# Eighteen pairs of the second convolution FFN computed as seven block products

### Which function is being tuned?

```python
def _causal_dwconv(a, w, bias):          # a: (B, S, F); w: (3, F)
    ap = jnp.pad(a, ((0, 0), (CONV_WIDTH - 1, 0), (0, 0)))
    y = bias
    for k in range(CONV_WIDTH):
        y = y + ap[:, k:k + s] * w[k]
    return y

def _conv_ffn(h, w_up, conv_w, conv_b, w_down):     # FFN 0 and 1
    a, v = jnp.split(h @ w_up, 2, axis=-1)
    a = _causal_dwconv(a, conv_w, conv_b)
    return (jax.nn.silu(a) * v) @ w_down

# FFN 2 and 3, the second block:
x = x + (jax.nn.silu(h @ w_gate[l]) * (h @ w_up[l])) @ w_down[l]
```

### Which lines change?

FFN 1 gets the seven-product form for 18 of its 22 pairs: the last 7 of its first half and all 11 of its second (`STD[FFN1]` = 4 standard pairs at the start). Its own sums of the activation are made from H1H and H1L during the four standard pairs: VectorE adds high and low back together (`UB`, four instructions of 128x1024), makes four differences (`UV`) and their low parts (`UL`), ScalarE their high parts (`UH`). Three of the seven products read H1H and H1L directly. The signs differ from FFN 2 and 3: the weight sums of FFN 1 are differences where those add. All four weight sums stand on VectorE. The gate tile is put together in place in PSUM (`PS<-PS,KEPT1`), then convolved as before. In VectorE's order `rest_low`, the low parts of S4 and S3 for the next pair, moves from before this addition to behind it, ahead of the convolution; ScalarE takes the silu of pair s in the round of pair s+1. A new site "X" is used in turn with "W".

```diff
--- before.py
+++ after.py
-STD = 5
+STD = {FFN1: 4, FFN2: 5, FFN3: 5}
+FACTORS = {1: (((0, 1), (5,), (8,), ()), ((2,), (6,), (9,), ()), ((3,), (7,), (10,), ()), ((4,), (), (11,), ())),
...
-PAIRS = [t for t in range(FFN2, NTILE) if seven(t) and (t - FFN2) % 2 == 0]
+PAIRS = [t for t in range(FFN1, NTILE) if seven(t) and (t - FFN1) % 2 == 0]
+CONV = sum(1 for t in PAIRS if t < FFN2)
...
+                other = "X" if f0 == FFN1 else "G" if jj == n and not half else "H"
+                out[f0 + 30 * half + 2 * jj] = "W" if jj % 2 and other != "G" else other
...
+            def moving(m, k):
+                if f > 1:
+                    return (X[:, 1024 * m + 256 * k:1024 * m + 256 * k + 256] for X in (c.TH, c.TL))
+                if m in (0, 3, 4):
+                    return (part_of(X, k + (4 if m else 0), m // 4) for X in (c.H1H, c.H1L))
+                o = 1024 * {1: 0, 2: 1, 5: 2, 6: 3}[m] + 256 * k
+                return (X[:, o:o + 256] for X in (c.UH, c.UL))
...
+    def conv_factors_high(some):
+        for m in some:
+            q.wait_ge(c.uv, (5, 7, 8, 6)[m])
+            act(c.UH[:, 1024 * m:1024 * m + 1024], c.UV[:, 1024 * m:1024 * m + 1024]).then_inc(c.uh, 1)
...
+    def convolved(f, t, j):
+        q.wait_ge(*c.first_out(f, j))
+        act(c.Y[f][j % HC % 2][:, :], PS[BANK[t]][:, :], ACT.Identity,
+            scale=c.cols("ffn_conv_w", f * 66 + 44 + j), bias=c.cols("ffn_conv_b", f * 22 + j)).then_inc(c.ya, 1)
...
     def seven_kept(f, t0, j):
-        more, past = seven(t + 2), j % HC and seven(t - 2)
+        more, past, first = seven(t + 2), j % HC and seven(t - 2), j == STD[t0]
         if past:
             last_kept(f, t - 2)
-        if more:
+        if past and f < 2:
+            silu(f, j - 1)
+        if more and not first:
             weights_high(s + 1)
         q.wait_ge(c.prod, 5 * s + 1)
-        q.wait_ge(c.sa, 22 * (f - 2) + j)
-        act(c.KEPT1[:, 0:256], E[:, 256:512]).then_inc(c.kept, 1)
-        if past:
+        q.wait_ge(*c.first_out(f, j - 1))
+        act(c.KEPT1[f][:, 0:256], E[:, 256:512]).then_inc(c.kept, 1)
+        if past or first:
             gated_high(f, t0, j - 1)
+        if first:
+            rest_high(s)
+            weights_high(s + 1)
...
-        q.wait_ge(c.sa, 22 * (f - 2) + j + 1)
-        act(SI[:, :], SI[:, :], ACT.Silu).then_inc(c.si, 1)
+        if f < 2:
+            convolved(f, t, j)
+        else:
+            silu(f, j)
         if not more:
             last_kept(f, t)
+            if f < 2:
+                silu(f, j)
...
+    def conv_factors(some):
+        B = c.UB[:, :].rearrange("p (h k n t) -> p h k n t", h=2, k=4, n=2)
+        T = [c.UV[:, 1024 * m:1024 * m + 1024].rearrange("p (k t) -> p k t", k=4) for m in range(4)]
+        sums = {4: (0, B[:, 0, :, 1, :], B[:, 0, :, 0, :]), 5: (3, B[:, 1, :, 1, :], B[:, 0, :, 1, :]),
+                6: (1, B[:, 1, :, 1, :], T[0]), 7: (2, B[:, 1, :, 0, :], T[1])}
+        for n in some:
+            if n < 4:
+                tt(c.UB[:, 1024 * n:1024 * n + 1024], H, L, ALU.add).then_inc(c.uv, 1)
+            elif n < 8:
+                tt(T[m], a, b, ALU.subtract).then_inc(c.uv, 1)
+            else:
+                tt(c.UL[:, o:o + 1024], c.UV[:, o:o + 1024], c.UH[:, o:o + 1024].bitcast(F32), ALU.subtract
+                   ).then_inc(c.ul, 1)
...
     def seven_out(f, t0, j):
             second_low(s + 1)
-            rest_low(s + 1)
+            if f > 1:
+                rest_low(s + 1)
...
-        q.wait_ge(c.gl, 22 * f + j - 1 if j % HC > 1 else 0)
-        tt(SI[:, :], D[:, :], c.KEPT1[:, :], ALU.subtract).then_inc(c.sa, 1)
+        if f > 1:
+            q.wait_ge(c.gl, 22 * f + j - 1 if j % HC > 1 else 0)
+            tt(SI[:, :], D[:, :], c.KEPT1[f][:, :], ALU.subtract).then_inc(c.sa, 1)
+        else:
+            tt(D[:, :], D[:, :], c.KEPT1[f][:, :], ALU.add).then_inc(c.c1, 1)
+            if more:
+                rest_low(s + 1)
+            convolve(f, j, D)
```

More of the change, by code:

```diff
@@ L330, in sites @@
     out = {}
-    for f0 in (FFN2, FFN3):
+    for f0, n in STD.items():
         for half in range(2):
-            for jj in range(0 if half else STD, HC):
-                first = jj == STD and not half
-                out[f0 + 30 * half + 2 * jj] = "G" if first else "H" if jj % 2 == 0 else "W"
+            for jj in range(0 if half else n, HC):
+                other = "X" if f0 == FFN1 else "G" if jj == n and not half else "H"
+                out[f0 + 30 * half + 2 * jj] = "W" if jj % 2 and other != "G" else other
     return [out[t] for t in PAIRS]
@@ L535, in site @@
         t, x = PAIRS[s], SITE[s]
-        f0 = FFN3 if t >= FFN3 else FFN2
+        f0 = max(f for f in STD if f <= t)
         pairs = [p + 1 for p, y in zip(PAIRS, SITE) if p < t and y == x]
@@ L1440, in ffn @@
                     factors_high(f, {1: (0, 3, 4), 2: (5, 6)}.get(jj, ()))
-                if f > 1:
-                    if follow is not None:
-                        second_high(follow)
-                    gated_high(f, t0, j)
-                    if follow is not None:
-                        rest_high(follow)
-                    continue
-                q.wait_ge(c.gm, n)
-                if half and jj == 0:
-                    q.wait_ge(c.mm, mm_at(t0 + 29))
-                act(chunk(c.GH[f], jj), SI[:, :]).then_inc(c.gh, 1)
+                elif f == 1:
+                    conv_factors_high({2: (3,)}.get(jj, ()))
+                if follow is not None:
+                    second_high(follow)
+                else:
+                    gated_high(f, t0, j)
             if half:
@@ L1467, in ffn @@
                     split_x(n, gains, mm_at(t0 + 51))
-            if f > 1 and not half:
+            if f and not half:
                 second_high(PAIRS.index(t0 + 30))
@@ L2069, in gated_low, with convolve @@
            ).then_inc(c.gl, 1)
+    def convolve(f, j, P):
+        n, Y = 22 * f + j + 1, c.Y[f][j % HC % 2]
+        w = [c.cols("ffn_conv_w", f * 66 + 22 * x + j) for x in range(3)]
+        q.wait_ge(c.ya, n)
+        step(stt(Y[:, 1:512], P[:, 0:511], w[1], Y[:, 1:512], ALU.mult, ALU.add))
+        stt(Y[:, 2:512], P[:, 0:510], w[0], Y[:, 2:512], ALU.mult, ALU.add).then_inc(c.yc, 1)
     def seven_out(f, t0, j):
@@ L2100, in seven_out, with made_here @@
             gated_low(f, j)
+    def made_here(f, some):
+        if f > 1:
+            factors(f, some)
+        else:
+            conv_factors(some)
     def ffn(f, t0, v=None, gate=None, gains=None):
@@ L2159, in ffn @@
                 prep(t + 2)
-                if f > 1 and not half and n == 6:
+                if f and not half and n == 6:
                     first_sum(PAIRS.index(t0 + 30))
@@ L2163, in ffn @@
                     weights_low(PAIRS.index(t0 + 30))
-                elif f > 1 and not half and n == 7:
+                elif f and not half and n == 7:
                     third_sum(PAIRS.index(t0 + 30))
@@ L2168, in ffn @@
                 residual(RES[t0] + 8 * half, n, t, gate)
-                if f > 1 and not half and n == 7:
+                if f and not half and n == 7:
                     second_low(PAIRS.index(t0 + 30))
@@ L2515, in pool_program @@
                 tt(dst, dst, tp, ALU.add).then_inc(c.rq, 1)
-        for n in range(STD):
+        for n in range(STD[FFN2]):
             SI = c.SI[2][n % HC % 2][:, :]
```

116 lines of the change are left out of this document (71 added, 45 removed).

### Where does the old version spend its time?

One profiled execution on the slowest core, in us unless ns is written; L12 is line 12 of the kernel. 1 busy time (PEld: TensorE's weight loads), 2 busy tenths in 40 slices (PEclk: granted clock), 3 DMA queues, 4 the chain that ended last, 5 costly groups with the idle time before them and its releaser, 6 DMA issues.

```text
span 2608.2 us, 36367 instructions
## 1 busy us (share of the span) xinstructions
PE 2594.2 (99%) x15101; PEld 2172.1 (83%) x15101; DVE 1603.5 (61%) x2485; ACT 1125.5 (43%) x1702; POOL 69.9 (3%) x53
## 2 busy tenths in 40 slices
PE   9999999999999999999999999999999999999998
PEld 5788888978888888888888877898998877898997
DVE  7877777634444446643444666784874566784883
ACT  2343233543434344432334465552553466553553
POOL 0000000000000000000000010000000011000000
PEclk9999999999999999999999999999999999999999
DMA  9345745132222121222223211223233211223222
GB/s 407 133 182 207 281 193 196 71 118 67 80 81 82 69 78 66 97 104 92 97 101 116 81 65 61 102 93 110 98 105 122 97 49 65 97 99 119 84 99 86
DMA packets 46758, 296.75 MB, mean 114 GB/s; under 512 B 5121, under 2 KB 7297, under 8 KB 17410
## 3 DMA queue, kind: packets, MB, share of 16 engines
q1 hardware_dynamic: 46592, 294.42, 30.6%
q10 hardware_dynamic: 2, 0.00, 0.0%
HBM read 292.30 MB, written 2.10 MB: 113 GB/s over the span
## 4 chain that ended last, share of the span: by engine, by line
PE 97%; ACT 1%; DVE 1%; issue 0%; DVEq 0%; POOL 0%; ACTq 0%; POOLq 0%
PE PS L645 95%; PE PS L703 1%; ACT WH L1198 0%; DVE AA L1772 0%; DVE XT L1772 0%; ACT AA L1198 0%; DVE Tb L1772 0%; DVE WL L1772 0%; ACT H1H L1198 0%; ACT TMP L1198 0%; DVE SPL L1775 0%; DVE Vb L2200 0%; ACT QHH L1198 0%; DVE H2Lb L1772 0%; DVE XT L1775 0%
## 5 line engine op out<-in xcount | busy, mean ns | idle before, releaser
L1772 DVE TENSOR_TENSOR WL<-RAW,WH 128x1024 fp32r<-128x1024 f32 (+1 forms) x332 | 437.3, 1317 | 414.5 <-ACT WH L1198 412.7
L645 PE MATMUL PS<-H1H,WH 128*128 128x512 f32 (+1 forms) x1600 | 614.8, 384 | 0.4 <-DVE H1L L1772 0.3
L645 PE MATMUL PS<-H1H,WL 128*128 128x512 f32 (+1 forms) x1600 | 602.9, 377 | 0.0
L645 PE MATMUL PS<-H1L,WH 128*128 128x512 f32 (+1 forms) x1600 | 602.7, 377 | 0.0
L1198 ACT ACTIVATE WH<-RAW 128x1024 fp32r<-128x1024 f32 (+1 forms) x332 | 369.7, 1113 | 235.5 <-PE PS L645 209.5
L645 PEld LDWEIGHTS PS<-H1H,WH 128*128 128x128 f32 x1600 | 301.1, 188 | 61.0 <-issue 5.4
L645 PEld LDWEIGHTS PS<-H1L,WH 128*128 128x128 f32 x1600 | 301.2, 188 | 57.6 <-issue 4.1
L645 PEld LDWEIGHTS PS<-H1H,WL 128*128 128x128 f32 x1600 | 301.0, 188 | 55.7
L645 PE MATMUL PS<-H2Hb,WH 128*128 128x512 f32 (+1 forms) x408 | 160.9, 394 | 0.0
L645 PE MATMUL PS<-H2Lb,WH 128*128 128x512 f32 (+1 forms) x408 | 154.3, 378 | 0.0
L645 PE MATMUL PS<-H2Hb,WL 128*128 128x512 f32 (+1 forms) x408 | 154.3, 378 | 0.0
(11 more groups left out here) (323 smaller groups left out, 4589.2 us busy)
## 6 DMA issues: line engine op xcount, KB each, us to landing
RAW<-stream SPq DMA_DIRECT2D x169, 1024.0 KB, 4.8
AR<-stream SPq DMA_DIRECT2D x56, 1024.0 KB, 7.3
RAW<-stream SPq DMA_DIRECT2D x64, 704.0 KB, 4.0
RT<-ret SPq DMA_DIRECT2D x2, 1536.0 KB, 6.7
MIX<-stream SPq DMA_DIRECT2D x4, 640.0 KB, 16.2
XT<-xt SPq DMA_DIRECT2D x4, 512.0 KB, 4.9
y<-XT SPq DMA_DIRECT2D x16, 128.0 KB, 1.8
MIX<-stream SPq DMA_DIRECT2D x1, 1024.0 KB, 16.8
```

The lines of the kernel that those rows point to most:

```text
L645: return nc.tensor.matmul(out, weights, moving, start=start, stop=stop, skip_group_check=True)
L1772: return nc.vector.tensor_tensor(out, a, b, op)
```

### How fast was the old version?

| | us |
|---|---|
| median of 3 runs | 2611.12 (2610.83 to 2611.56) |
| the profiled execution, its own time | 2610.05 |
| its span, first to last instruction | 2608.2 |
| TensorE busy in the span | 2594.2 (99%) |
| VectorE busy | 1603.5 (61%) |
| ScalarE busy | 1125.5 (43%) |
| GpSimd busy | 69.9 (3%) |

### Did it help?

The edit hardly moved the run time (+0.15%).

Before 2610.90 us (median of 20 runs, 2610.20 to 2611.92), after 2614.76 us (20 runs, 2613.94 to 2615.38): ratio 1.0015, 95% interval 1.0009 to 1.0021. The forecast was 2614.5. The profiled execution of after has a span of 2612.7; in FFN 1 its times stand 0.37 later than those of before (TensorE's tile 3 starts at 1061.96 instead of 1061.59).

What follows compares the result with a forecast made beforehand. TensorE bounds the kernel now, and VectorE would bound FFN 1's new series. First half +6.5, second -3.5, ends +0.4 give +3.4 on the profiled 2610.05: 2613.4, or 2614.5 us as a median; range 2604 to 2621.

Steps and rivals of the forecast that it cites:

- VectorE becomes the bound of the series: In FFN 1's seven-product rounds VectorE needs 10.68 us against TensorE's 10.08, so TensorE stops ahead of S2.
- Starts, not durations: VectorE's round adds up start-to-start times, 0.60 us for 512 columns and 1.13 for 1024, not whole durations.
- rival 4: Starts follow whole durations on VectorE: round 11.4 us, total 2626.7 us; chance 2%.
- The pair without a wait: A seven-product pair takes TensorE 10.08 us against 10.88 standard: 0.80 gained each, 14.4 for 18 pairs in FFN 1.
- Rival 1: VectorE keeps up in FFN 1 and all 14.4 us arrive: 2596.7 us; chance 4%.
- The second half: FFN 1's second half, 11 pairs in 116 us: gained 8.8, lost 5.3, net -3.5 us.
- The halves' ends: At each half's end in FFN 1 the last GL comes late: 0.2 us each, together +0.4.
- The start: FFN 1's first half: VectorE's work is 5 us more than fits; TensorE's waits lose 8.6, first seven-product pair ends at 1107.5.
- The first half's net: FFN 1's first 7 new pairs gain 5.6 us and lose 12.1: net +6.5, first down tile at 1171.5.
- The total: FFN 1's parts sum to +3.4 us: 2613.4 from the profiled execution, 2614.5 as a median.
- Rival 2: The start of FFN 1's series is hidden and VectorE bounds only the series: 2606.2 us; chance 16%.
- Rival 3: A late ScalarE-VectorE handover inside FFN 1's round leaves VectorE idle: 2620 us at 0.4 a round; chance 24%.

Runs made afterwards that it cites:

- the filled gaps: Against the changed kernel, 13 and 14 extra matmuls filled TensorE's two idle gaps at the start of FFN 1; 2614.71 us.
- the run with the short addition: Against the changed kernel, VectorE's addition of KEPT2 in FFN 1 made on 32 of its 512 columns only; 2610.18 us.
- the run with the other start: Against the changed kernel, the same instructions at the start of FFN 1's first half put in another order; 2611.96 us.

### Why was the prediction right, step by step?

- **VectorE becomes the bound of the series: right, and shown.** The round was forecast at 10.68, from FFN 2's round and a convolution, and is 10.66; there are 14 of them, and TensorE waits ahead of S2 for KEPT1. An instruction more on VectorE costs its 0.60 in each round, an order that removes the named wait changes nothing clear of noise, and an instruction moved to GpSimd, placed where it hinders VectorE little, gives TensorE the pace.
- **Starts, not durations: right.** From start to start the addition takes 0.60 and the low part of 1024 columns 1.13, as in the earlier trace rows; rival 4 is out. The section that the prediction draws on there (the Trainium skill, page "VectorE: DVE Perf Modes", section "The DRAIN you can't avoid") goes on to say that an instruction that is not held starts earlier. These rows show such earlier starts, so rival 4 read half of it.
- **The pair without a wait: mis-sized.** The earlier trace rows gave 10.08 from FFN 2; in FFN 1 it is 9.93 to 9.98 (84 starts 0.1187 apart instead of 0.120). The gain on offer was 18 x 0.92 = 16.6 instead of 14.4. In the 14 rounds that VectorE sets, the greater gain is lost again as a greater wait; only the other four pairs keep it, some 0.5. Rival 1's 2596.7 was therefore 2 too high; why FFN 2's matmuls are 1% slower was not tried.
- **The second half: right.** 11 pairs in 115.80, forecast 116; alone it is worth 2.7 in measured time (2610.57 to 2607.88).
- **The halves' ends: mis-sized.** GL comes late at both, as forecast, but each costs 0.62 and not 0.2: the eight down tiles of the first half take 60.46 (1171.22 to 1231.68) instead of 59.84 (1164.98 to 1224.82), with 0.29 in the bracket, and the second half's the same. The prediction's 0.1 for a restart comes from no row, and a stop costs some 0.3 more than its bracket here.
- **The start: the right sum from a partly wrong list.** Forecast were waits of 3.3 (tile 6), 0.3, 0.6, 2.9 (S1), 0.6 and 0.8 and a pair ending at 1107.5, which is 1107.87 with the shift of after; it ended at 1107.58. In the trace only tile 6 (2.97) and S1 (1.77) wait; A11, A12 and A22 do not. In their place stand the two stretches at half clock: 8 matmuls in 3.53 instead of 1.82, and 17 in 3.54 instead of 2.04, together 3.2. That these cancel is no accident, as the filled gaps show: taking the half clock away brings waits back and no time, so time lost on TensorE had taken the place of waits, and the date of the first pair's end came from the other two queues. The prediction had VectorE's queue right and did not think of the clock.
- **The first half's net:** first down tile at 1171.22, forecast 1171.5 or 1171.87 with the shift; net loss 5.9 instead of 6.5.
- **The total: right, with errors that cancel.** FFN 1 was forecast at +6.5 - 3.5 + 0.4 = +3.4 and is +5.9 - 3.9 + 1.2 = +3.2. That the sum is only 0.2 off is luck: its terms are off by 0.4 to 0.8, in both directions. The medians differ by 3.9.
- **Rival 2**, a hidden start, did not happen in this order; with six standard pairs and a new order for ScalarE's first pair it nearly did (2599.42, with two pairs fewer). **Rival 3**, a late handover that leaves VectorE idle, is absent here. It shows up when VectorE's round is given 0.5: 0.23 of waiting in the run with the short addition.

### What carries over to other kernels?

When a change trades TensorE's columns for elementwise work, add up the start-to-start times of the whole round of the engine that gets the work, before counting TensorE's gain. A wait that the profile names (here ScalarE's copy) can be the last link of a loop that another engine drives: an engine without idle time is the one to relieve, and one instruction added to it is the cheapest proof. Sums that prepare a series need as much slack as they have work, or more pairs over which to spread it. A slow stretch of an engine is a cost only where that engine sets the date behind it: ask what it would have waited for.

### What did the hardware show beyond the forecast?

- TensorE's granted clock fell from 1.00 to 0.52 behind gaps of 2.97 and 1.77 of after and was back at 1.00 at 1085.0 and 1102.0; the waits of 0.45 in the rounds left it at 1.00. The length of the gap alone does not decide: the same 2.97 ahead of tile 6 in the run with third_sum on GpSimd, and the 3.16 in the run with the other start, left it at 1.00. What decides is not shown. Timeline and window of the first of these runs, and a window of the second, from the end of its gap:

```profile
1080.94 0.50 PE L658 MATMUL PS<-H1H,WH 128*128 128x512 f32 x1 [2.97 <-DVE WL L1817]
```
```profile
1080.94:1084.50 3.56, 3.56 (x16) 2.95 (x17) 3.32 (x4) 1.96 (x4) 0.00 (x0) 1.00 0.02 5
```
```profile
1098.36:1102.00 3.64, 3.12 (x24) 2.91 (x24) 3.54 (x6) 1.28 (x3) 0.00 (x0) 1.00 0.69 236
```

- GpSimd's 128x512 subtraction (1.30) delays a VectorE addition with both inputs in SBUF (0.68 becomes 0.94 to 1.08, at most 1.34), and leaves the convolution and the addition in PSUM at 1.53 and 0.69.
- A 128x32 addition in PSUM that the next instruction waits for costs 0.30 from start to start; 512 columns cost 0.80.
